# Two thirds of a down projection by seven block products instead of eight, by token

**Profiler page.** One profiled execution on the slowest core, in us unless ns is written; L12 is line 12 of the kernel. 1 busy time (PEld: TensorE's weight loads), 2 busy tenths in 40 slices (PEclk: granted clock), 3 DMA queues, 4 the chain that ended last, 5 costly groups with the idle time before them and its releaser, 6 DMA issues.

```text
span 1423.5 us, 18253 instructions
## 1 busy us (share of the span) xinstructions
PE 1412.1 (99%) x6673; PEld 1166.6 (82%) x6673; DVE 803.0 (56%) x1059; ACT 551.4 (39%) x736; POOL 41.5 (3%) x54
## 2 busy tenths in 40 slices
PE   9999999999999999999999999999999999999998
PEld 7888888888888888888888877777798888888887
DVE  5555644666456445454464647577677544564571
ACT  7543222323234423314234435557545423342442
POOL 1000000000000000000000000000000000001010
PEclk9999999999999999999999999999999999999999
DMA  7244455245432244253432312121132232234211
GB/s 241 93 133 133 152 176 179 82 148 166 145 118 89 89 150 146 89 171 123 133 91 87 119 59 90 52 67 60 60 119 89 88 118 89 88 111 140 89 44 60
DMA packets 132995, 159.33 MB, mean 112 GB/s; under 512 B 2641, under 2 KB 123583, under 8 KB 132943
## 3 DMA queue, kind: packets, MB, share of 16 engines
q1 hardware_dynamic: 125728, 130.82, 28.4%
q0 software_dynamic: 6592, 27.37, 5.9%
q10 hardware_dynamic: 623, 0.43, 0.1%
HBM read 156.51 MB, written 2.10 MB: 111 GB/s over the span
## 4 chain that ended last, share of the span: by engine, by line
PE 93%; DVE 4%; ACT 1%; issue 1%; POOL 0%; DVEq 0%; POOLq 0%; ACTq 0%
PE bank L626 25%; PE bank L627 25%; PE bank L628 25%; PE bank L916 5%; PE aux L1146 1%; PE bank L1146 1%; PE bank L750 1%; PE bank L749 1%; PE bank L748 1%; PE bank L1048 1%; PE bank L1049 1%; PE bank L1050 1%; DVE weights_lo L1666 1%; PE aux L767 1%; PE bank L929 0%
## 5 line engine op out<-in xcount | busy, mean ns | idle before, releaser
L626 PE MATMUL bank<-operand_hi,weights_hi 128*128 128x512 f32 x1568 | 611.7, 390 | 0.0
L628 PE MATMUL bank<-operand_hi,weights_lo 128*128 128x512 f32 x1568 | 610.2, 389 | 0.0
L627 PE MATMUL bank<-operand_lo,weights_hi 128*128 128x512 f32 x1568 | 610.1, 389 | 0.0
L1186 ACT ACTIVATE weights_hi<-raw 128x1024 fp32r<-128x1024 f32 (+1 forms) x230 | 239.5, 1049 | 320.4 <-PE bank L628 314.9
L1666 DVE TENSOR_TENSOR weights_lo<-raw,weights_hi 128x1024 fp32r<-128x1024 f32 (+1 forms) x230 | 284.3, 1239 | 125.2 <-ACT weights_hi L1186 119.6
L626 PEld LDWEIGHTS bank<-operand_hi,weights_hi 128*128 128x128 f32 x1568 | 294.4, 188 | 61.4 <-issue 0.8
L628 PEld LDWEIGHTS bank<-operand_hi,weights_lo 128*128 128x128 f32 x1568 | 294.4, 188 | 61.2
L627 PEld LDWEIGHTS bank<-operand_lo,weights_hi 128*128 128x128 f32 x1568 | 294.4, 188 | 60.4
L1191 ACT ACTIVATE operand_hi<-value 128x512 f32 (+1 forms) x80 | 50.6, 633 | 117.2 <-DVE value L1896 34.0
L1676 DVE TENSOR_TENSOR operand_lo<-value,operand_hi 128x512 fp32r<-128x512 f32 (+1 forms) x80 | 57.9, 724 | 35.4 <-ACT operand_hi L1191 35.4
L1937 DVE SCALAR_TENSOR_TENSOR evacuated<-bank,inverse_rms_diagonals 128x512 f32<-128x512 f32 x32 | 22.1, 690 | 89.2 <-PE bank L628 89.2
(11 more groups left out here) (339 smaller groups left out, 1310.2 us busy)
## 6 DMA issues: line engine op xcount, KB each, us to landing
raw<-in_w_in SPq DMA_DIRECT2D x39, 1024.0 KB, 5.2
raw<-in_w_ff SPq DMA_DIRECT2D x32, 1024.0 KB, 5.2
ada_or_attention<-in_w_ada POOLq DMA_DIRECT2D x16, 1536.0 KB, 7.9
raw<-in_w_up SPq DMA_DIRECT2D x22, 1024.0 KB, 5.0
raw<-in_w_out SPq DMA_DIRECT2D x8, 1024.0 KB, 5.1
raw<-in_w_down SPq DMA_DIRECT2D x8, 1024.0 KB, 5.0
raw<-in_w_proj_a SPq DMA_DIRECT2D x4, 1024.0 KB, 6.7
raw<-in_w_proj_b SPq DMA_DIRECT2D x4, 1024.0 KB, 6.5
```

The source lines that it names most:

```text
L626: pe.matmul(dst[:, :], wh, ah, start=(kt == 0), stop=False)
L627: pe.matmul(dst[:, :], wh, al, start=False, stop=False)
L628: mm = pe.matmul(dst[:, :], wl, ah, start=False, stop=(kt == k_tiles - 1))
L1186: act.activation(slot[:, 0:k_tiles * P].rearrange("p (k n) -> p k n", n=P), src[:, :, k % 2 * P:(k % 2 + 1) * P], ACT.Copy).then_inc(w_hi_ ...
```

**Starting point.**

- time, median of 3 (lowest to highest): 1425.78 us (1425.56 to 1425.88)
- profiled execution: time, span of the trace: 1425.45 us, 1423.5 us
- TensorE matmuls: busy, share, instructions: 1412.1 us, 99%, 6673
- VectorE: busy, share, instructions: 803.0 us, 56%, 1059
- ScalarE: busy, share, instructions: 551.4 us, 39%, 736
- GpSimd: busy, share: 41.5 us, 3%
- mean granted TensorE clock: 0.999

**Computes.**

```python
def second_block(x, c, ...):
    ...
        h2 = modulate(rms_norm(x, g_norm2[l]), shift2, scale2)
        u = causal_depthwise_conv(h2 @ w_up[l], w_conv[l], b_conv[l])   # (512, 2*2816)
        val, gte = jnp.split(u, 2, axis=-1)
        x = x + (1 + gate2[:, None, :]) * ((val * jax.nn.silu(gte)) @ w_down[l])   # w_down (2816, 1024)
    return rms_norm(x, g_final)
```

**Change tried.** For each of the two rounds of 1024 hidden features, the down product (512 tokens by 1024 by 1024) is cut into halves of all three dimensions and made of seven half products, with their sums, instead of eight. Its matmuls now hold the tokens and stream the weights. A half product has four steps over the hidden features, two blocks of 128 tokens and three matmuls of parts each. VectorE makes sums and differences of the hidden halves and of the weight quarters; the products accumulate in two pairs of PSUM banks, and ScalarE (first time) or VectorE takes them into a result by token. The residual is written to DRAM ahead of this, since its place holds weight quarters, and read back behind it. The result is scaled by the gate and added to the turned residual's banks by VectorE, which was done per feature before. The first round's index is 0. The diff, cut:

```diff
+PRODUCTS = 7
+SIDES = 2
+PAIRS = KT // 2
+INTO_X = {0: 0, 2: 1, 4: 2, 6: 3}
+INTO_V = {1: 0, 3: 1, 5: 2}
+PIECE_OF = {0: 0, 1: 0, 2: 1, 3: 1, 4: 2, 5: 2, 6: 3}
+PIECES = 4
+PRODUCT_STEPS = [(0, 0), (0, 1), (0, 2), (1, 0), (1, 1), (1, 2), (0, 3), (1, 3)]
+PRODUCT_STEPS += [(m, kt) for m in range(2, PRODUCTS) for kt in range(PAIRS)]
...
+        def slot_of(k, swap):
+            return (k + 2 * swap) % 4
+        def product_slot(c, m, h):
+            return 2 * ((m + c) % 2) + h
+        def product_slot_free(c, m, h):
+            if m < 2:
+                return tile_done, 4 * (F["mlp"] + 4 * c + 3) + 2 * m + h + 1
+            if h == 0:
+                return half_used, PRODUCTS * c + m - 1
+            return product_done, SIDES * (PRODUCTS * c + m - 1)
+        def tile_slot_free(c, k):
+            if k % 2 == 0:
+                return half_used, PRODUCTS * c + 6 + k // 2
+            return product_done, SIDES * (PRODUCTS * c + 6 + k // 2)
+        def operand_view(part, m, i, n=1):
+            whole, extra = ((hi0, kept_r), (lo0, scores_r))[part]
+            buf, first = (whole, m) if m < 4 else (extra, m - 4)
+            blocks = buf[:, 0:(4 if m < 4 else 3) * 2 * S].rearrange("p (m i t) -> p m i t", i=PAIRS, t=HALF_S)
+            return blocks[:, first:first + n, i, :]
+        def piece_source(piece):
+            if piece == 0:
+                return hidden[:, :, 0, :], 0, 2
+            if piece == 3:
+                return hidden[:, 1:2, 1, :], 6, 1
+            return combined[:, 2 * piece - 2:2 * piece, :], 2 * piece, 2
...
+            def quarter(c, half, j):
+                sp.dma_start(slabs(raw[j][:, :]), down_quarter(c, j, half)).then_inc(quarter_landed[j], 16)
+            for j in range(2):
...
-                        unit(F["mlp"] + 6 * c + 4 + i, j, w_down, KT * c, 2 * UNIT * i + UNIT * j)
-            sp.dma_start(down_raw.rearrange("p (k n) -> p k n", n=S), rows(w_down)[:, 2 * KT:2 * KT + LAST_K, S:2 * S])\
-              .then_inc(down_landed, 16)
-            for i in range(3):
+                        unit(q + i, j, w_up, 0, D * c + UNIT * i + F2 * j)
+                for j in range(2):
+                    sp.wait_ge(w_lo_done, 4 * (q + 3) + 2 * j + 2)
+                    quarter(c, 0, j)
+                done = SIDES * PRODUCTS * c
+                sp.wait_ge(b_lo_done, done + 2)
+                up_unit(q + 4, 0, D * (c + 1))
+                sp.wait_ge(b_lo_done, done + 4)
+                quarter(c, 1, 1)
+                sp.wait_ge(b_lo_done, done + 12)
+                up_unit(q + 4, 1, D * (c + 1) + F2)
+            sp.wait_ge(b_lo_done, 2 * SIDES * PRODUCTS)
+            sp.dma_start(slabs(down_raw), rows(w_down)[:, 2 * KT:2 * KT + LAST_K, S:2 * S]).then_inc(down_landed, 16)
+            for i in range(1, 3):
                 for j in range(2):
...
+            for c in range(2):
+                done, summed = SIDES * PRODUCTS * (c - 1), 8 * c
+                if c > 0:
+                    pool.wait_ge(b_lo_done, done + 6)
+                    pool.wait_ge(t_summed, summed)
+                for e in range(2):
+                    pool.dma_start(slabs(t2_raw[e][:, :]), down_quarter(c, 1, 1, 2 * e, 2)).then_inc(t2_landed, 16)
+                if c > 0:
+                    pool.wait_ge(b_lo_done, done + 13)
+                pool.dma_start(slabs(t4_raw[0]), down_quarter(c, 1, 0, 0, 2)).then_inc(t4a_landed, 16)
+                if c == 0:
+                    pool.wait_ge(operand, MADE["n4"] + 2 * KT)
+                    pool.dma_start(x_dram[:, :], x[:, :]).then_inc(x_spilled, 16)
+                    pool.wait_ge(x_spilled, 16)
+                else:
+                    pool.wait_ge(b_lo_done, done + 14)
+                pool.dma_start(slabs(t1_raw), down_quarter(c, 0, 0)).then_inc(t1_landed, 16)
+                pool.dma_start(slabs(t3_raw), down_quarter(c, 0, 1)).then_inc(t3_landed, 16)
+                pool.wait_ge(b_lo_done, done + SIDES * PRODUCTS + 8)
...
+            def down_by_halves(c):
+                for m, kt in PRODUCT_STEPS:
+                    banks_of, read, order, per_round = ((x_banks, x_read, INTO_X, 8) if m in INTO_X else
+                                                        (v_banks, v_read, INTO_V, 6))
+                    if kt % 2 == 0:
+                        pe.wait_ge(b_lo_done, SIDES * (PRODUCTS * c + m) + kt // 2 + 1)
+                    pe.wait_ge(a_lo_done, PIECES * (PAIRS * c + kt) + PIECE_OF[m] + 1)
+                    slots = [product_slot(c, m, h) for h in range(2)]
+                    for b in range(2):
+                        if kt == 0 and per_round * c + 2 * order[m] > 0:
+                            pe.wait_ge(read, per_round * c + 2 * order[m] - (1 - b if order[m] > 0 else 0))
+                        ah, al = (operand_view(part, m, kt)[:, 0, b * P:(b + 1) * P] for part in range(2))
+                        wh, wl = (w[slots[kt // 2]][:, kt % 2 * S:(kt % 2 + 1) * S] for w in (w_hi, w_lo))
+                        for n, (lhs, rhs) in enumerate(((ah, wh), (al, wh), (ah, wl))):
+                            mm = pe.matmul(banks_of[b][:, :], lhs, rhs, start=(m in (0, 1, 3) and kt == 0 and n == 0),
+                                           stop=(kt == PAIRS - 1 and n == 2), skip_group_check=True)
+                        if kt == PAIRS - 1:
+                            mm.then_inc(product_done, 1)
+                        elif kt == 1 and b == 1:
+                            mm.then_inc(half_used, 1)
             def mlp_round(c, first):
                 with pe.Fori(first, 4) as i:
-                    stream_quad(F["mlp"] + 6 * c + i, 1, n4_made(1))
-                with pe.Fori(0, 2) as i:
-                    stream_quad(F["mlp"] + 6 * c + 4 + i, 0, made(MADE["mlp"] + KT * c))
+                    stream_quad(F["mlp"] + 4 * c + i, 1, n4_made(1), swap=c)
+                down_by_halves(c)
...
             def turn_block(b):
+                if b == 0:
+                    pe.wait_ge(x_back, 16)
+                    pe.wait_ge(x_read, 2 * 8)
+                    pe.wait_ge(v_read, 2 * 6)
                 if b >= 2:
                     for k in (2 * b - 4, 2 * b - 3):
                         pe.wait_ge(bank_read[k], F["last_down"])
                 for n in range(KT):
                     pe.matmul(down_banks[b][n // 4][:, n % 4 * P:(n % 4 + 1) * P], tile(x, n)[:, b * P:(b + 1) * P],
-                              ident[:, :], start=(n % 4 == 0), stop=True, is_transpose=True, skip_group_check=True)
+                              ident[:, :], start=(n % 4 == 0), stop=True, is_transpose=True, skip_group_check=True)\
+                      .then_inc(x_turned_back, 1)
...
                         dst = down_banks[b][half]
+                        if kt == 0:
...
+            q = F["last_up"] + 2
+            stream(q, (0, 1), 1, n4_made(1))
             for b in (0, 1):
                 turn_block(b)
+            for k in (2, 3):
+                stream(q, (k,), 1)
...
+            def round_quarter(c, m, h):
+                if h == 0:
+                    landed, count = {0: (quarter_landed[0], 16 * (c + 1)), 1: (quarter_landed[1], 16 * (2 * c + 1)),
+                                     2: (t_summed, 8 * c + 6), 3: (t_summed, 8 * c + 2), 4: (t_summed, 8 * c + 4),
+                                     5: (quarter_landed[1], 16 * 2 * (c + 1)), 6: (t_summed, 8 * c + 7)}[m]
+                    act.wait_ge(landed, count)
+                elif m == PRODUCTS - 1:
+                    act.wait_ge(t_summed, 8 * (c + 1))
+                act.wait_ge(*product_slot_free(c, m, h))
+                act.activation(w_hi[product_slot(c, m, h)], product_raw[m][h][:, :], ACT.Copy).then_inc(b_hi_done, 1)
+            def round_pieces(c, i):
+                pair = PAIRS * c + i
+                act.wait_ge(value, VALUED["mlp"] + 2 * pair + 2)
+                if c > 0:
+                    act.wait_ge(product_done, SIDES * PRODUCTS * c)
+                for piece in range(PIECES):
+                    if piece in (1, 2):
+                        act.wait_ge(s_made, 4 * pair + 2 + piece)
+                    src, m, n = piece_source(piece)
+                    act.activation(operand_view(0, m, i, n), src, ACT.Copy).then_inc(a_hi_done, 1)
...
+                    if i < 3:
+                        weights(q + 1, k, swap=c)
+                    else:
+                        round_quarter(c, k // 2, k % 2)
+                    if k >= 2:
+                        act.wait_ge(bank_read[k], q + 1)
+                        if k == 2 and pair > 0:
+                            act.wait_ge(a_lo_done, PIECES * pair)
+                        act.activation(tb(k - 2), yb[:, k * S:(k + 1) * S], ACT.Silu).then_inc(silu_done, 1)
+                if i == 3:
+                    round_quarter(c, 2, 0)
+                round_pieces(c, i)
...
+            def begin_y(row, half, m, sign):
```

(198 more changed lines are left out.)

74 lines of the change are left out of this document (52 added, 22 removed).

**Estimate beforehand.** TensorE was taken to bound the MLP, by the distance between matmuls: 1425.8 - 10.9 saved + 5 of waits = 1419.9 us; predicted 1419.5 us, range 1415.5 to 1424.5.

**Outcome.** The edit saved 0.65% of the run time.

| | before | after |
|---|---|---|
| time, median (lowest to highest) | 1425.83 us (1425.56 to 1426.04) | 1416.47 us (1416.41 to 1416.86) |
| ratio, 95% interval | | 0.9935 [0.9918, 0.9952] |
| profiled execution: time, span | 1425.45 us, 1423.5 us | 1416.52 us, 1414.9 us |
| VectorE busy | 803.0 us | 861.6 us |
| TensorE matmul instructions | 6673 | 6625 |

The kernel became 9.36 us faster. The spans of the two traces differ by only 8.6 us: the first matmul of the main stream starts at 55.9 us in the trace before and at 56.7 us in the trace after, long ahead of the change, and from there to the end the two differ by 9.4 us.

The account below looks back on a forecast made before the run.

Parts of the forecast that it names:

- the main term: Down product, both rounds: 24 fewer matmuls in each, 48 x 0.227 = 10.9 us off TensorE's path.
- the term of the waits: New TensorE waits in the two rounds, behind the last up tile and between half products, together some 5 us.
- price them by their distance: TensorE in the MLP: a matmul costs the distance between starts, 0.227 us, not its length.
- a stall of 2 to 3 us in each round: Behind the last up tile: VectorE needs about 10 us, TensorE has 8.2 us of products not needing the last pair.
- under 1 us between half products: Down part: small TensorE waits for weight parts between half products, under 1 us.
- VectorE's work fits: VectorE's summed work fits: 20 to 21.5 of 21.8 us in quads three and four, 26 to 32 of 38 in down parts.
- the strongest way to a slower kernel: VectorE falls behind 1 us at each of fourteen half products, plus first stalls: about 1434 us; chance of slower 0.07.
- the residual's reload, the gate scaling and the bank additions: Beside TensorE's work: these have tens of us of slack or few us of work; no cost was set.

**Why the prediction was right, and which of its steps failed.**

In the second down projection, the part over 2048 of the 2816 hidden features is now made, in two rounds, of seven half products each in place of eight. I forecast 1419.5 us, from 10.9 us of matmuls saved less about 5 us of waits; 1416.47 us was measured, against 1425.83 before. The direction and the main term were right, the term of the waits was mis-sized, and the one wait that came stood where I had put nothing.

- **The main cause, shown.** 48 matmuls of 128x512 fewer, at 0.227 us from one start to the next: 10.9 us. With the seventh half product run twice in each round, so that eight are paid for and all else of the change stays, the kernel took 1427.47 us, 1.5 us above the 1425.99 of the kernel before in the same runs: with the eighth product back, the whole gain and a little more is gone. To price them by their distance and not by their listed 0.39 us (which gives 18.7 us) was the step that carried the forecast. Holding tokens and streaming weights has the same pace: 168 matmuls took 38.10 us, 0.2268 each.
- **Wrong: a stall of 2 to 3 us in each round before the step that wants the last pair of hidden tiles, and under 1 us between half products.** There was none; no gap is left in either round's 38.10 us. I put VectorE's work behind the last up tile at about 10 us against 8.2 us of products that don't need it; it was ready 7.9 us after the products began, 0.24 us ahead. The mis-sized term is VectorE's lag. The pieces that I listed (taps, a weight sum, a weight part, the gate product, four hidden sums, a low part) come to 7.1 us by my prices, so some 3 us of my 10 were lag from the tile before; VectorE came to the last tile 1.2 us after the products began, and the pieces took 6.7 us. They are a little shorter in a row, as a 128x1024 one starts 1.13 us before the next (1.22 listed) and a 128x512 one 0.60 (0.69 listed), and my 1.3 us for a weight part was a mean that holds one of 5.08 us. The wait itself is real and near: with the two first products run one after the other TensorE waited 3.7 us in each round, its clock fell to half behind each wait, and the kernel took 1428.31 us, all of the gain gone; with one more weight part on VectorE it waited 0.9 us in each round and took 1419.26 us. So the steps of the second product, put ahead of the step that wants the last pair, hide it, with a quarter us to spare.
- **Right: VectorE's work fits.** It had 17 to 19 us of work in the third and fourth quads of 21.8 us (forecast 20 to 21.5) and 28 to 32 us in the down parts of 38.1 us (forecast 26 to 32). The quads came out lower in part because I set out from 14 us, where the trace before has 13.0 to 13.1 in them. That it falls behind at each product, the strongest way to a slower kernel, did not happen.
- **Wrong: the residual's reload, the gate scaling and the bank additions cost nothing, as they have tens of us of slack or little work.** The one wait that the change brought is at the end: TensorE stood 1.1 us for the low part of the last hidden features, and the 24 matmuls behind it took 0.3 us longer than at full pace. VectorE fell behind by four scalings of the result (4.9 us of listed length) and by GpSimd's two products beside it, which stretched a low part from 0.69 to 3.58 us and the four scalings from 4.63 to 7.94 us together; four of the bank additions, 2.4 us, stand in the same chain of waits. Without the scalings the kernel took 1414.71 us, without GpSimd's products 1415.01 us, both without that wait. Before, the same stretch of a low part (3.62 us) was there and harmless: the last low part was still ready 3.1 us ahead. The 16 transposes that now stand ahead of the last two tiles took another 1.75 us of cover away; neither putting them back alone nor leaving out the bank additions was tried.

So 10.9 - 1.4 = 9.5 us, and 9.36 us were measured. My terms give 1425.8 - 10.9 + 5 = 1419.9 us, from which I named 1419.5, 3.0 us too high: none of the 5 us of waits that I forecast came, and none of the 1.4 us that came was forecast. That the second miss offsets part of the first is luck.

**What to carry to other kernels.**

When TensorE sets the time, leaving out matmuls pays what they take from one start to the next, if the added vector work keeps each deadline: for every step look at when the last operand lands, not at the sum of the work. Here products that don't need the last operand stand in front of the one that does, and they hid a wait of 3.7 us in each round that would have cost 1.9 us more by the clock. The few us of work put on VectorE near the end, beside GpSimd's, were where 1.4 us of the gain leaked; the trace before showed what such a neighbour does, in a low part of 3.62 us.

**What the runs showed of the hardware that was not expected.**

- A wait of TensorE of 3.7 us brought the granted clock to 0.50 behind it, and the 150 matmuls up to the round's end took 35.91 us for 34.02; waits of 0.9 to 1.5 us left it at 1.00. At that full clock the first matmuls behind such a wait were still a little slower: 24 took 5.74 us for 5.45, 132 took 30.2 us for 29.9.
- A VectorE subtraction or product of two SBUF operands that ran while GpSimd multiplied was stretched until 0.5 to 1.1 us behind GpSimd's end: 0.69 to 3.58 us, and one 128x1024 scaling 1.22 to 4.53 us; with GpSimd's product left out they are back. It went the other way too: GpSimd's second product took 4.48 us beside the scalings, 3.50 us where they were left out. The Trainium skill, "GPSIMD Engine Reference", Specifications, lists GpSimd's SBUF interfaces as shared with VectorE, in contention with its instructions of two SBUF inputs; these runs agree.
